# A table of MLP weight sums that also holds the two plain quadrants

## The edit

The table has seven slots per block instead of five, in the order in which the seven products use them: slots 1 and 4 hold the plain quadrants. In the first half two DMAs per block store these quadrants from `wbA` or `wbB`, as soon as the block has landed; the five sums are stored by three DMAs instead of two, after the third, third and last sum. A load into `wbA` or `wbB` now also waits until all stores of the block that was there have landed, since two of them read that buffer; so do the first loads of `wd`, which lie over these buffers. In the second half each piece of a block is one DMA from the table.

```diff
-    w1s_d = nc.dram_tensor("w1_sums", [DEPTH, 8, 128, 5, 4, 256], BF16).ap()
+    w1s_d = nc.dram_tensor("w1_sums", [DEPTH, 8, 128, 7, 4, 256], BF16).ap()
...
-    T_IN = (8, 4, 8, 4)
+    T_IN = (4, 4, 4, 4)
...
-                    nc.tensor.wait_ge(d_w1, 96 * (l * 4 + b // 2 + 1))
+                    nc.tensor.wait_ge(d_w1, 64 * (l * 4 + b // 2 + 1))
...
                 here = d_wd[piece] if b % 2 == 0 else d_w1
-                if piece == 0:
-                    dma(out=w1t[b % 2][:, 0], in_=w1s_d[l, b, :, 0]).then_inc(here, 16)
-                    dma(out=w1t[b % 2][:, 1], in_=cols(w1_d[l], b * 512, 256)[:, 0:4, :]).then_inc(here, 16)
-                elif piece == 2:
-                    dma(out=w1t[b % 2][:, 4], in_=cols(w1_d[l], b * 512 + 256, 256)[:, 4:8, :]).then_inc(here, 16)
-                    dma(out=w1t[b % 2][:, 5], in_=w1s_d[l, b, :, 3]).then_inc(here, 16)
-                else:
-                    dma(out=w1t[b % 2][:, n], in_=w1s_d[l, b, :, (1 if piece == 1 else 4):(3 if piece == 1 else 5)]).then_inc(here, 16)
+                dma(out=w1t[b % 2][:, n], in_=w1s_d[l, b, :, n]).then_inc(here, 16)
...
                         nc.gpsimd.wait_ge(v_w, l * 8 + b - 1)
+                        nc.gpsimd.wait_ge(d_st[b % 2], 80 * (l * 4 + b // 2))
                         block_load(l, b)
...
                             nc.gpsimd.wait_ge(v_w, l * 8 + 7 + j // 2)
+                            nc.gpsimd.wait_ge(d_st[j // 2], 320 * (l + 1))
...
             for b in range(8):
-                sums = wst[b % 2]
-                nc.sync.wait_ge(o_w, l * 32 + 4 * b + 2)
-                dma(out=w1s_d[l, b, :, 0:2], in_=sums[:, 0:2]).then_inc(d_st[b % 2], 16)
+                if b % 2 == 0:
+                    nc.sync.wait_ge(d_wA, val_a(l, "up%d" % (b // 2)))
+                else:
+                    nc.sync.wait_ge(d_wB, val_b(l, "up%d" % (b // 2)))
+                w, sums = wbs[b % 2], wst[b % 2]
+                dma(out=w1s_d[l, b, :, 1], in_=w[:, 0:4, 0:256]).then_inc(d_st[b % 2], 16)
+                dma(out=w1s_d[l, b, :, 4], in_=w[:, 4:8, 256:512]).then_inc(d_st[b % 2], 16)
+                nc.sync.wait_ge(o_w, l * 32 + 4 * b + 3)
+                dma(out=w1s_d[l, b, :, 0], in_=sums[:, 0]).then_inc(d_st[b % 2], 16)
+                dma(out=w1s_d[l, b, :, 2:4], in_=sums[:, 1:3]).then_inc(d_st[b % 2], 16)
                 nc.sync.wait_ge(o_w, l * 32 + 4 * b + 4)
                 nc.sync.wait_ge(v_w, l * 8 + b + 1)
-                dma(out=w1s_d[l, b, :, 2:5], in_=sums[:, 2:5]).then_inc(d_st[b % 2], 16)
+                dma(out=w1s_d[l, b, :, 5:7], in_=sums[:, 3:5]).then_inc(d_st[b % 2], 16)
```

More of the change, by code:

```diff
@@ L1358, in down @@
                             for slot in range(2):
-                                nc.scalar.wait_ge(d_st[slot], 128 * (l + 1))
+                                nc.scalar.wait_ge(d_st[slot], 320 * (l + 1))
                         if hf == 1 and prod == 0 and tt == 0:
@@ L1725, in up_first @@
                         if b >= 2:
-                            nc.vector.wait_ge(d_st[b % 2], 32 * (l * 4 + b // 2))
+                            nc.vector.wait_ge(d_st[b % 2], 80 * (l * 4 + b // 2))
                         v.tensor_tensor(out=wst[b % 2][:, 4], in0=wbs[b % 2][:, 4:8, 0:256], in1=wbs[b % 2][:, 4:8, 256:512],
@@ L1960, in first_sum @@
             if b >= 2:
-                nc.gpsimd.wait_ge(d_st[b % 2], 32 * (l * 4 + b // 2))
+                nc.gpsimd.wait_ge(d_st[b % 2], 80 * (l * 4 + b // 2))
             w, out = wbs[b % 2], wst[b % 2]
@@ L2071, in pool @@
                         if b == 0:
-                            nc.gpsimd.wait_ge(d_st[0], 128 * (l + 1))
-                            nc.gpsimd.wait_ge(d_st[1], 128 * (l + 1))
+                            nc.gpsimd.wait_ge(d_st[0], 320 * (l + 1))
+                            nc.gpsimd.wait_ge(d_st[1], 320 * (l + 1))
                         table_block(l, b)
```

## The computation

```python
for i in range(DEPTH):                      # DEPTH = 2, SEQ = 2048, D_MODEL = 1024
    ...                                     # mixer: gated linear attention and dilated attention
    xn = rmsnorm(h, pre_mlp_g[i])
    f = jnp.square(jax.nn.relu(xn @ w_mlp_in[i])) @ w_mlp_out[i]     # 1024 x 4096, 4096 x 1024
    h = h + rmsnorm(f, post_mlp_g[i])
    h = h + jax.nn.sigmoid(h @ w_ple_gate[i]) * (p[i] @ w_ple_proj[i])
```

## The kernel as it stood

| | |
|---|---|
| time, median of 3 runs | 1780.77 us (1778.87 to 1978.73) |
| profiled execution | 1785.38 us, span 1784.3 us |
| TensorE matmul busy | 1664.4 us, 93% |
| VectorE / ScalarE / GpSimd busy | 65% / 51% / 31% |
| HBM read / written | 265.31 MB / 73.40 MB |
| first product, first half, layer one | 412 to 530.5 us |
| first product, second half, layer one | 626 to 733 us |

### Its profile

How to read it: one execution, slowest core, us unless ns; L and a number is a source line. 1 busy time by engine, 2 the same in 40 slices (tenths; PEclk the granted TensorE clock), 3 DMA queues, 4 the chain that set the end, 5 groups by cost and what they waited for, 6 DMA issues and landing times.

```text
span 1784.3 us, 34275 instructions; the slowest of 8 cores (1752.3 to 1784.3 us)
## 1 busy us (share of the span) xinstructions
PE 1664.4 (93%) x11440; PEld 824.1 (46%) x11440; DVE 1159.1 (65%) x1511; ACT 904.6 (51%) x1528; POOL 560.3 (31%) x566
## 2 busy tenths in 40 slices
PE   5998989799999989999888989997999999899998
PEld 2444556544444434444334445665444444344443
DVE  4666777686446768476585667776954567673866
ACT  7456766663333167414533577676633502673143
POOL 3371263205651132120124613731166312221100
PEclk9999999899999999999899999998999999999999
DMA  9976575884768566467999656758767766665696
GB/s 233 188 165 110 128 182 146 129 242 101 159 175 203 160 150 157 131 191 145 208 189 204 143 98 153 183 128 172 196 144 165 200 181 155 142 160 142 177 144 188
DMA packets 262746, 293.01 MB, mean 164 GB/s; under 512 B 144432, under 2 KB 212272, under 8 KB 262320
## 3 DMA queue, kind: packets, MB, share of 16 engines
q0 software_dynamic: 91824, 163.30, 44.6%
q1 hardware_dynamic: 170752, 127.51, 26.8%
HBM read 265.31 MB, written 73.40 MB: 190 GB/s over the span
## 4 chain that ended last, share of the span: by engine, by line
PE 62%; DMA 17%; DVE 8%; issue 7%; ACT 3%; POOL 1%; DVEq 0%; ACTq 0%; SPq 0%; POOLq 0%
PE pp L989 21%; PE pp L514 15%; PE pp L905 6%; PE pp L750 4%; DMA wbA<-w_mlp_in 4%; DMA wbB<-w_mlp_in 4%; PE pp L875 4%; PE pp L835 4%; DMA wbV<-w_in 2%; DMA wbA<-w_in 2%; PE pp L774 2%; PE pp L796 2%; PE pp L712 1%; PE pp L695 1%; DMA w1t<-w_sums 1%
## 5 line engine op out<-in xcount | busy, mean ns | idle before, releaser
L989 PE MATMUL pp<-wd,hidT 128*128 128x512 bf16 x1536 | 332.8, 379 | 0.0
L989 PEld LDWEIGHTS pp<-wd,hidT 128*128 128x128 bf16 x1536 | 150.3, 98 | 181.2
L1209 ACT ACTIVATE ebf<-pp 128x1024 bf16<-128x1024 f32 (+1 forms) x152 | 146.0, 1008 | 79.9 <-PE pp L796 78.7
L1716 DVE SCALAR_TENSOR_TENSOR hidT<-pp,sqr 128x512 bf16<-128x512 f32 x128 | 88.1, 691 | 121.4 <-ACT sqr L1300 121.4
L2087 POOL DMA_DIRECT2D wd<-w_sums x112 | 59.6, 533 | 323.9 <-PE pp L989 297.2
L1300 ACT ACTIVATE sqr<-pp 128x512 f32<-128x512 f32 x128 | 76.4, 597 | 151.9 <-PE pp L514 141.5
L514 PE MATMUL pp<-wgt,hT 128*128 128x512 bf16 x512 | 120.3, 390 | 10.2 <-DMA hT<-xs 7.8
L905 PE MATMUL pp<-x2T,w1t 128*128 128x512 bf16 x512 | 122.8, 382 | 6.8 <-DMA w1t<-w_sums 6.8
L835 PE MATMUL pp<-ebf,Vn 128*128 128x128 bf16 x1200 | 97.1, 230 | 26.5 <-DVE sums L1634 14.6
L514 PE MATMUL pp<-x2T,wbA 128*128 128x512 bf16 x512 | 112.1, 379 | 5.1 <-DVE hidT L1716 4.1
L514 PE MATMUL pp<-x2T,wbB 128*128 128x512 bf16 x512 | 111.8, 379 | 3.1 <-DMA wbB<-w_mlp_in 3.1
(11 more groups left out here) (210 smaller groups left out, 3302.8 us busy)
## 6 DMA issues: line engine op xcount, KB each, us to landing
wd<-w_sums POOLq DMA_DIRECT2D x112, 512.0 KB, 4.4
h<-x SPq DMA_DIRECT2D x32, 512.0 KB, 11.9
Vn<-v_natural SPq DMA_DIRECT2D x16, 768.0 KB, 7.7
w_sums<-wst SPq DMA_DIRECT2D x16, 768.0 KB, 3.4
w1t<-w_sums POOLq DMA_DIRECT2D x48, 256.0 KB, 4.8
wqG<-w_mlp_out POOLq DMA_DIRECT2D x16, 512.0 KB, 6.9
w_sums<-wqG SPq DMA_DIRECT2D x16, 512.0 KB, 6.1
wqA<-w_mlp_out POOLq DMA_DIRECT2D x16, 512.0 KB, 7.0
```

Of the source, the lines that this page charges most:

```text
L989: ins = nc.tensor.matmul(product_bank(prod, tt), lhsT=hidden(prod, 4 * j + kc, tt), rhs=wd[j][:, kc, :], start=(j == 0 and kc == 0), stop= ...
L1209: act_(out=ebf[:, g % NE, :].rearrange("p (h q) -> p h q", h=2)[:, :, lo:512], in_=PP[g % 2][:, :].rearrange("p (h q) -> p h q", h=2)[:, : ...
L1716: v.scalar_tensor_tensor(out=hidT[:, k // 2, (k % 2) * 512:(k % 2 + 1) * 512], in0=bank(HB[k % 4]), scalar=0.0, in1=sqr[:, k % 2, :], op0= ...
```

## Measured

About level: a run takes 0.49% more time than it did.

The changed kernel takes 1785.43 us, the kernel before 1779.72 us (medians of 20 runs each). The ratio is 1.0049, with a 95% interval of 1.0037 to 1.0062: some 6.6 to 11 us slower, 8.7 us by the ratio.

A forecast was written before the change was run, and what follows sets the result against it. The load cycle was taken to pace the MLP's first half: 15.7 us from load to load against 13.97 us of matmuls. About +3 us there and -6 to -7 us in the second half, net about -4: 1777 us, range 1768 to 1792.

The forecast's parts named there:

- the wait is free from the fourth block on: First half of the MLP: the added wait holds only the third block's load, by about 1 us per layer.
- A longer load costs full price only in layer one: First half of the MLP: TensorE loses 1.72 us before a block in layer one, less in layer two.
- The bytes: First half: 512 KB of plain stores per block mostly fit a nearly empty DMA gap; rest 0 to 0.5 us a block.
- strongest way to the other side: First half: the new stores run into the loads, 1.5 us on each of twelve gated loads, giving 1792 us.
- The forecast of the second half: Second half: four table DMAs per block instead of six remove 3 us or more of stall per layer, -6 to -7 us.

## Review

### Why the prediction was wrong

**What was forecast, and what came.** The forecast was 4 us faster, 1777 us; the kernel got 8.7 us slower (ratio 1.0049, 1.0037 to 1.0062), 1785.43 us. The time lies inside the forecast's range of 1768 to 1792, but on the other side of no change.

**The main cause.** The change makes each load into the two weight buffers of the MLP's first half wait until every store of the block that was there has landed, the last store of sums included. Put alone into the kernel before, with no new store and no new byte, these waits made that stage 6.3 us longer over the two layers (232.86 against 226.53 us, means over the eight cores) and the second product after it 1.7 us longer, and the time rose by the factor 1.0057 (1.0036 to 1.0078). With all the changed kernel's stores kept, and only the wait narrowed to the two plain stores, the stage took 229.0 and 229.3 us in two executions (changed kernel 233.4 and 233.8), and the ratio fell from 1.0051 to 1.0011, measured side by side.

**The step that failed: "the wait is free from the fourth block on".** The forecast charged the wait to the third block alone, about 1 us per layer. It rested on one load, issued at 445.29, five microseconds after the issue of the store that would gate it (440.31, slowest core). Two things were wrong with it. First, a gate opens when the store has landed, not when it is issued, and this one landed after 4.5 us, 0.4 us ahead of the load; the kernel before, core 5, DMA issues from 440.2 to 441 (KB, us to landing):

```profile
w_sums<-wst SPq DMA_DIRECT2D x1, 768.0 KB, 4.5
```

Second, that load was a late one: the block before it had landed late, and GpSimd's sum stood ahead of the load. Over all cores, in the kernel before, a load left 1.3 us after the matmuls of the block in between began, and the store that would gate it landed 1.2 us after the load had left, in the mean; the landing came later than the load in 82 of 96 cases. In the changed kernel the store left 0.1 us after VectorE's last sum of the block and landed 4.2 us after its issue, and the load followed 0.6 us later: 4.9 us after VectorE's sum instead of 2.55, and 3.2 us after the matmuls of the block in between began, instead of 1.3. GpSimd's sum was over before the store had landed for 91 of 96 loads, so the wait ended last for nearly every block and not only for the third. The Trainium skill, "DMA: Bandwidth & Descriptors", section "Anatomy of one DMA — SWDGE (gpsimd) path", gives a DMA of GpSimd's path a fixed cost of about 2 us, most of it the receipt of the last write, heaviest for HBM. The gating store here is on SyncE's queue, and its trace has the 4.2 us as a whole, not split into transfer and receipt.

**Why a delay of 1.9 us costs only 0.6 us a block.** Before, a load left 1.3 us after the matmuls of the block in between began (its lag) and took 11.8 us from issue to first reader (its transfer), 13.1 in sum, under the 13.97 us of a block of matmuls: 0.85 us of slack. In the changed kernel they are 3.2 and 11.1, 14.3 in sum. The delayed load moves faster, and what is left over the block's length, a good 0.3 us by the means and more where single loads come late, is paid in each of six blocks in both layers. Block for block, TensorE started every 14.6 us in layer one instead of 14.0.

**"A longer load costs full price only in layer one"** was wrong for the same reason: it was read from one core; over eight cores both layers were at 113.3 us before and lost 3.6 and 3.2 us.

**The bytes.** The forecast put the plain stores into a gap in which the DMA was nearly empty, and gave them 0 to 0.5 us a block. They do fill it (share 0.08 before, 0.96 after, in one such window). With the wait narrowed, the stores and all else in the first half cost 2.4 and 2.8 us over both layers in two executions, some 0.2 us for each of the twelve gated loads. That term was sized rightly, though it isn't even: 0.0 and 0.6 us in layer one, 2.4 and 2.1 in layer two, much of it on single cores (122.6 us on one core in the first execution, 121.1 on another in the second). Two executions of the same first half lie 1.3 us apart, so its size is known only roughly. The forecast's "strongest way to the other side", 1.5 us on each of twelve gated loads, had the right loads but named the stores' bytes as the cause and not the wait.

**The gain.** The forecast of the second half, 6 to 7 us, was right in kind: the waits for the operand table are gone. It was about twice what came. With the table reads put alone into the kernel before (sums in place of the plain quadrants), that stage took 204.86 instead of 208.25 us over both layers, 3.4 us less. The stall of 3.68 us that the forecast rested on was that of the slowest core; over eight cores such waits came to 4.2 us for both layers together. Waits for VectorE's sums in that stage rose by 2.1, from 6.3 to 8.4 us. So the waits fell by 2.1 us in all, and the other 1.3 of the 3.4 us are matmuls that ran slowly behind a stall: the kernel before, core 1, first the matmuls and then a window (us, busy times of PE, PEld, DVE, ACT and POOL, granted clock, DMA share, GB/s):

```profile
637.24 1.86 PE L905 MATMUL pp<-x2T,w1t 128*128 128x512 bf16 x4 [3.72 <-DMA w1t<-w_sums]
636.80:640.10 3.30, 2.86 (x7) 1.02 (x8) 0.00 (x0) 0.85 (x2) 0.00 (x0) 0.50 1.18 298
```

The granted clock there was 0.50, the lower level of 1.2 GHz, and such matmuls took 631 ns instead of 379. The kernel before had 5.4 slow matmuls per core in this stage over both layers, the kernels with four table reads per block none. Not every long stall brought them: the slowest core's 3.68 us did not.

**The sum in its place.** The first half's first product +6.9 us, the second product after it +1.0 us (its first loads wait for stores too), the second half's first product -3.4 us: +4.5 us as a mean over the cores, against the 8.7 us measured, whose interval is 6.6 to 11 us. The choice of the slowest core doesn't explain the rest: it stood 10 to 13 us above the mean of the eight in every kernel. The mean over the eight cores itself, averaged over runs, set beside the sum of these three stages (us longer than the kernel before in the same rounds, 95% interval):

```text
                                                    mean of 8 cores   the three stages
waits alone                                         +8.7 +- 2.2       +7.3
stores and waits, second half's loads as before     +6.4 +- 1.8       +6.8
changed kernel, again                               +8.0 +- 2.9       +4.9
wait narrowed                                       +4.1 +- 2.8       -1.1
wait narrowed, again                                +1.8 +- 3.0       -0.7
table reads alone                                   -1.2 +- 2.7       -4.4
```

Without the table reads, stages and times agree. The four rows with them took 2.5 to 5 us longer than their stages say. So the 3.4 us gained in the second half can be seen in that stage and not in the time. The intervals are too wide to call this shown, and where the time goes is left open: the part between the two MLPs, which no variant touches, ran 455 to 463 us in the eight profiled executions.

### What to carry to other kernels

When a change puts a wait on a transfer ahead of another transfer, compare the time at which the gate opens, its issue plus its landing time in that stage of the trace, with the time at which the gated instruction leaves on a typical core and block: not with one row of the slowest core, which is often a late one. A buffer should wait only for the transfers that read it; a counter shared with later stores makes it wait for those as well. And a double-buffered load with 0.85 us of slack in 14 has no room for a wait that looks short: with the waits alone the loads left 1.3 us later, and that cost 6.3 us over twelve loads. Last, a stall removed in one stage is a gain only when the time shows it.

### What was not expected of the hardware

Loads that left later moved faster, but only in some kernels: 11.0 to 11.1 us from issue to the first reader against 11.8, in both executions of the changed kernel and in that of its first half alone. With the waits alone it stayed at 11.77 us, although the loads left 1.3 us later than before. The changed kernel also stores its sums in other pieces and at other times, 256 and 512 KB after GpSimd's third sum in place of 512 KB after its second, and 512 KB in place of 768 after VectorE's. That alone doesn't do it either: with the same stores and the wait narrowed, the transfer was 12.0 us. It took both together; why was not tried.

The same bytes did not cost the same in both layers: with the narrowed wait layer two lost 2.4 and 2.1 us against before, and the loads of `wbB` on one core took 15.2 to 15.4 us, while layer one lost 0.0 and 0.6 us. Whether layer two is more sensitive, and why, was not tried.

A stall of 3 to 4 us for the operand table often cost more than itself: in the kernel before the granted clock was 0.50 right behind five of the six stalls of over 3 us in this stage, and matmuls took 631 ns instead of 379.
